# Ordering a mixer's attention steps by pairs of heads, and weighing both heads of a pair in one bank

**Profile.** The page is one execution under the profiler, slowest core; times in us unless marked ns, Lnnn a source line. Parts: engine busy times, 40 slices in busy tenths (PEclk is TensorE's granted clock), DMA queues, the critical chain, the costliest instruction groups (busy, mean ns, idle before and its releaser), DMA issues. The chain is left out here.

```text
span 3766.4 us, 58660 instructions
## 1 busy us (share of the span) xinstructions
PE 3642.5 (97%) x24921; PEld 3014.7 (80%) x24921; DVE 2162.8 (57%) x3353; ACT 1537.2 (41%) x2423; POOL 335.0 (9%) x325
## 2 busy tenths in 40 slices
PE   7999899999999999999999998999999998999998
PEld 4887688888888888878888777777888777778887
DVE  4734766455466444465227776755367867644375
ACT  3224633111354322354226435643266436633364
POOL 0030220000000000000000005410000015310000
PEclk9999999999999999999999999999999999999999
DMA  5530013333212111122323311113232311022231
GB/s 194 176 109 5 7 46 112 124 123 123 87 62 69 62 57 65 65 79 90 100 89 101 91 56 35 28 46 101 79 111 90 91 47 31 20 90 79 90 101 67
DMA packets 262767, 301.24 MB, mean 80 GB/s; under 512 B 9371, under 2 KB 229426, under 8 KB 262514
## 3 DMA queue, kind: packets, MB, share of 16 engines
q1 hardware_dynamic: 260433, 293.41, 24.3%
q10 hardware_dynamic: 2080, 4.19, 0.3%
HBM read 284.14 MB, written 2.10 MB: 76 GB/s over the span
## 5 line engine op out<-in xcount | busy, mean ns | idle before, releaser
L536 PE MATMUL banks<-h_halves,w_halves 128*128 128x512 f32 x3708 | 1370.8, 370 | 14.1 <-DVEq L428 10.6
L538 PE MATMUL banks<-h_halves,w_halves 128*128 128x512 f32 x3708 | 1365.0, 368 | 0.0
L540 PE MATMUL banks<-h_halves,w_halves 128*128 128x512 f32 x3708 | 1359.6, 367 | 0.0
L536 PEld LDWEIGHTS banks<-h_halves,w_halves 128*128 128x128 f32 x3708 | 699.0, 189 | 146.8 <-issue 13.8
L540 PEld LDWEIGHTS banks<-h_halves,w_halves 128*128 128x128 f32 x3708 | 697.5, 188 | 118.5
L538 PEld LDWEIGHTS banks<-h_halves,w_halves 128*128 128x128 f32 x3708 | 698.7, 188 | 115.6 <-issue 1.4
L263 DVE TENSOR_TENSOR w_halves<-work,w_halves 128x2048 fp32r<-128x2048 f32 (+1 forms) x212 | 482.5, 2276 | 486.0 <-ACT w_halves L258 485.9
L258 ACT ACTIVATE w_halves<-work 128x2048 fp32r<-128x2048 f32 (+1 forms) x212 | 401.8, 1895 | 387.4 <-PE banks L540 363.6
L258 ACT ACTIVATE h_halves<-kept 128x512 fp32r<-128x512 f32 (+1 forms) x520 | 332.8, 666 | 282.3 <-PE banks L540 235.6
L263 DVE TENSOR_TENSOR h_halves<-kept,h_halves 128x512 fp32r<-128x512 f32 (+1 forms) x514 | 356.8, 735 | 137.4 <-ACT h_halves L258 136.3
L1130 DVE SCALAR_TENSOR_TENSOR kept<-kept 128x512 f32<-128x512 f32 x280 | 189.8, 749 | 9.9 <-DMA kept<-in_mod_w 9.9
(11 more groups left out here) (415 smaller groups left out, 4685.3 us busy)
## 6 DMA issues: line engine op xcount, KB each, us to landing
work<-in_w_ff SPq DMA_DIRECT2D x64, 1024.0 KB, 5.3
work<-in_ffn_w_in SPq DMA_DIRECT2D x44, 1024.0 KB, 5.1
kept<-in_mod_w SPq DMA_DIRECT2D x40, 1024.0 KB, 5.1
work<-in_odd_w_in SPq DMA_DIRECT2D x24, 1024.0 KB, 5.2
work<-in_w_in SPq DMA_DIRECT2D x24, 1024.0 KB, 5.2
work<-in_ffn_w_out SPq DMA_DIRECT2D x16, 1024.0 KB, 5.3
work<-in_even_w_in SPq DMA_DIRECT2D x13, 1024.0 KB, 5.3
work<-in_odd_w_out SPq DMA_DIRECT2D x8, 1024.0 KB, 5.3
```

The lines of the kernel that those rows point to most:

```text
L536: nc.tensor.matmul(o, low[:, k - a, fc], rh[:, tc], start=opens, stop=False, skip_group_check=shared)
L538: nc.tensor.matmul(o, high[:, k - a, fc], rl[:, tc], start=False, stop=False, skip_group_check=shared)
L540: mm = nc.tensor.matmul(o, high[:, k - a, fc], rh[:, tc], start=False, stop=(k == K - 1), skip_group_check=shared)
```

**Old kernel.**

- median of 3 runs: 3773.4 us (3767.73 to 3790.59)
- profiled execution: 3768.21 us, its span 3766.4 us
- mean granted TensorE clock: 0.989
- TensorE (PE) busy: 3642.5 us, 97%
- VectorE (DVE) busy: 2162.8 us, 57%
- ScalarE (ACT) busy: 1537.2 us, 41%
- weighing matmuls of both mixers (L3400): 384 records

**Task.**

```python
def diff_attention(q, k, v, lam_q1, lam_k1, lam_q2, lam_k2, subln_w, layer_idx):
    ...
    def block(args):
        q_blk, blk = args
        s = jnp.einsum("bqmd,bkmd->bmqk", q_blk, kf)
        qpos = blk * Q_BLOCK + jnp.arange(Q_BLOCK)
        dist = jnp.abs(qpos[:, None] - kpos[None, :]).astype(f32)
        p = jax.nn.softmax(s - slopes[:, None, None] * dist, axis=-1)
        p = p.reshape(B, H, 2, Q_BLOCK, S)
        a = p[:, :, 0] - lam * p[:, :, 1]
        return jnp.einsum("bhqk,bkhe->bqhe", a, vf)
    ...
# gated_deltanet, per direction: chunk_gated_delta solves a unit triangular system
# of 64 x 64 in each chunk and carries a 64 x 64 state over 8 chunks
```

**Patch.** The steps are ordered by pairs of heads: for each pair and each block of queries the even head's step and then the odd one's. The slots in which steps begin stay as they were. Only the odd step weighs: it issues the four matmuls of both heads, in turn, the even head into rows 0 to 63 of the bank's columns and the odd head into rows 64 to 127; one copy of 128 rows takes both out. The waits are restated for the new order, that of the stack loads among them: a buffer is free once the last step of the head two before has its scores.

```diff
-    weigh_bank = lambda hh: core.ps[hh, 7, 2 * P:3 * P]
+    weigh_bank = core.ps[:, 7, 2 * P:3 * P]
...
-    steps = [(h, i) for h in range(6) for i in range(4)]
+    steps = [(2 * b + e, i) for b in range(3) for i in range(4) for e in range(2)]
...
-    begins = [LV * h + 2 * i + 2 for h, i in steps]
+    begins = [LV * (s // 4) + 2 * (s % 4) + 2 for s in range(N)]
+    weighed_before = lambda s: sum(1 for n in range(1, N, 2) if begins[n] + 4 <= begins[s] + 3)
...
+    def odd_step(t, lag):
+
+        s = step_at(t, lag)
+        return s if s is not None and s % 2 else None
...
                 if h >= 2:
-                    sp.wait_ge(scored, 8 * (h - 1))
+                    sp.wait_ge(scored, 2 * steps.index((h - 2, 3)) + 2)
...
             def turn_step(s, part):
                 if part == 0:
                     pe.wait_ge(subtracted, s + 1)
-                    if s:
-                        pe.wait_ge(out_done, s)
+                    if weighed_before(s):
+                        pe.wait_ge(out_done, weighed_before(s))
...
             def weigh(s):
-                h, i = steps[s]
                 pe.wait_ge(turned_copied, 2 * s + 2)
                 for j in range(4):
-                    mm = nc.tensor.matmul(weigh_bank(half(h)), pl.vt_diff[:, j * DIFF_W + h * HD:j * DIFF_W + (h + 1) * HD],
-                                          pl.at[s % 2][:, cc(j)], start=(j == 0), stop=(j == 3))
+                    for n in (s - 1, s):
+                        h, i = steps[n]
+                        mm = nc.tensor.matmul(weigh_bank[half(h)], pl.vt_diff[:, j * DIFF_W + h * HD:j * DIFF_W + (h + 1) * HD],
+                                              pl.at[n % 2][:, cc(j)], start=(j == 0), stop=(j == 3))
                 mm.then_inc(weighted, 1)
...
-                    for s, work in ((step_at(t, 4), weigh), (step_at(t, 3), lambda s: turn_step(s, 0))):
-                        if s is not None:
-                            work(s)
+                    if odd_step(t, 4) is not None:
+                        weigh(odd_step(t, 4))
+                    if step_at(t, 3) is not None:
+                        turn_step(step_at(t, 3), 0)
...
                 if part == 0 and s >= 2:
-                    act.wait_ge(weighted, s - 1)
+                    act.wait_ge(weighted, s // 2)
...
             def out(s):
                 h, i = steps[s]
-                act.wait_ge(weighted, s + 1)
-                nc.scalar.activation(u2(core, 4 + h // 2)[half(h), cc(i)], weigh_bank(half(h)), ACT.Copy).then_inc(out_done, 1)
+                act.wait_ge(weighted, s // 2 + 1)
+                nc.scalar.activation(u2(core, 4 + h // 2)[:, cc(i)], weigh_bank, ACT.Copy).then_inc(out_done, 1)
...
-                if step_at(t, 4) is not None:
-                    out(step_at(t, 4))
+                if odd_step(t, 4) is not None:
+                    out(odd_step(t, 4))
```

**Effect.** Slower: a run takes 0.76% more time than it did.

The changed kernel takes 3802.1 us as the median of 11 runs (3794.4 to 3832.2), the kernel before, on the same chips, 3772.6 us (3767.5 to 3790.6). The ratio is 1.0076, with a 95% interval of 1.0058 to 1.0094: slower by about 29 us. The profiled executions differ by 27 us, 3793.6 against 3766.4 us of span.

What follows compares the result with a forecast made beforehand. The prediction took TensorE to set the pace in the middle of a mixer; 14 us from overlapped weighing plus 2 us from fewer copy waits made 16 us saved, so 3757 us, with a range of 3742 to 3776 us.

Steps and rivals of the forecast that it cites:

- work taken from TensorE there should shorten the stage nearly by its length: Middle of a mixer stage: TensorE, busy 36.77 of 40 us, sets the pace, so removed weighing shortens the stage.
- the last stretches of a mixer: Mixer's last slots: they only drain the chain of states; 2 pairs of 12 counted as lost at each end.
- 14 us were forecast: Weighing in both mixers: at most 26 us fall away, 17 us without the ends, and 80% of that, 14 us.
- the stretch at 0.50 in the first head: Mixer's first slots: VectorE and the loads set the pace and the clock falls to 0.50, so pairs there count as lost.
- The halves overlap: Weighing matmuls: two column halves run side by side, 16 records in 1.09 us, so the second head comes free.
- The waits for copies: Evictions on ScalarE halve from 48 to 24; TensorE waited 4.5 us for them, half of that goes, 2 us.
- The late stacks: Stack loads of heads 2 to 5 in each mixer: 5 us late each, TensorE stands 40 us, kernel takes 3797 us.

**Why the prediction was wrong.**

**The main cause.** The prediction was 3757 us, 16 us faster; the kernel took 3802.1 us, where the one before took 3772.6 us. The changed kernel is slower because TensorE is granted half its clock in each of the first four heads of both mixers, where before that happened only in the first: the mean clock of a mixer went from 0.97 to 0.88, the period of a head from 32.4 us to between 35.8 and 37.3 us, and the two mixers together from 405.5 to 425.8 us. With the order of before and only the even steps' weighing cut to a quarter the kernel lost as much: 3805.1 us, 1.0096 of the time of the kernel before on the same chip. With the changed kernel weighing the even heads a second time for nothing, the loss was gone: 3776.3 us, a ratio of 1.0005. So what costs is the time that the weighing left empty on TensorE. It costs where a wait takes its place: in the fifth head a slot lost its weighing too, but TensorE waited there for no more than 0.43 us, and the clock stayed at 1.00.

**The step that failed: "work taken from TensorE there should shorten the stage nearly by its length".** It was read from TensorE's busy share, 36.77 of 40 us. But that share is a mean over slots with different limits. A head has seven slots, one for each level of its inverse, and two of them lost their weighing. In the slot of level 3 of the second head the stretch from the state products to the next turning matmuls takes 3.68 or 3.69 us whether TensorE weighs for 1.09 us there, for 0.43 us, not at all, or for 1.09 us with 1.03 us of matmuls that compute nothing ahead: VectorE's results end it. In the slot of level 6, 0.48 of 1.09 us came through. In the last stretches of a mixer, which the prediction had mostly written off, 2.4 us came through. At an undisturbed clock that is, as an estimate, 4 x 0.48 + 2.4 = 4.3 us a mixer, 9 us in both, where 14 us were forecast.

**What turned the sign: the clock was taken as given.** The prediction saw the stretch at 0.50 in the first head and put it down as a place where nothing is won, with VectorE and the loads setting the pace. In the row that it read TensorE was busy for 4.00 of 4.00 us and the DMA share was 0.01: TensorE at half its clock set the pace there. The prediction didn't ask what kept the clock at 1.00 in the other heads. TensorE's work did, narrowly: in the second head, among matmuls on 32x32 tiles, it already waited 0.40 and 0.97 us for VectorE with a weighing between. Without it the waits are 0.40, 1.01 and 0.97 us close together, and the clock falls around the last of them. No single wait there is longer than about a microsecond. In the first mixer three periods of heads cost 12.4 us, against 2.4 us won at its end.

**The halves overlap, as forecast.** Both heads' 16 records take 1.09 us, as one head's 8 did.

**The waits for copies: forecast 2 us won, measured none.** TensorE waited 4.5 us for them before and 4.7 us after, ten times in both; the copies that fell away were never waited for.

**The late stacks: named as the strongest way to the other side, with 40 us.** The changed kernel shows one such wait in each mixer, 0.97 and 0.54 us, both in the fourth head. There they stand among the waits ahead of the clock's fall and may have a part in it. The falls in the first three heads have no such wait ahead, and the kernel with only the even steps' weighing cut fell in all four heads without one. So they are not the main cause. The order by pairs alone did cost 0.66%, but with matmuls that compute nothing in the slot of level 3 it took 3768.6 us against 3769.2 us for the old order with the same filler. So what the order loses, it loses through the clock, and it disappears with it. The two losses don't add: the order alone 0.66%, the weighing cut alone 0.96%, the whole change 0.76%.

**What stays open.** Why the order alone moves the falls of the clock (in its first mixer none in the first head behind the opening slots, and a long one in the fourth) although TensorE's work and waits are nearly those of before, no run shows. The changed kernel that weighed the even heads again has the same order and lost nothing. Which of the two emptied slots of a head matters more is not shown either, as no run filled one alone in the changed kernel. And the medians differ by about 29 us, the mixers of the profiled executions, which are among the fastest, by 20 us; that the rest lies in further falls of the clock in the slower runs fits their lower mean clocks (0.966 in the slowest, 0.978 in the profiled one), but no trace shows it.

**What to carry to other kernels.**

Before work is taken from TensorE in a stage of short matmuls and short waits, look at what ends each stretch and at the granted clock of that stage: where another engine sets the pace the work was free, and it may be what holds the clock up. A saving that leaves TensorE waiting can cost more than the work did. A few matmuls that compute nothing, placed exactly in the wait, cost less here than the falls of the clock: they took the reordered kernel from 1.0066 to 0.9971 of the time of the kernel before. No run put them into the changed kernel, so whether its overlapped weighing would then be worth anything isn't shown. Judge such a change by the granted clock by stretch, not by the busy time, which rose here from 3642.5 to 3655.3 us because the same matmuls ran slower.

**What the runs showed of the hardware.**

- Waits of 0.40, 1.01 and 0.97 us, with small matmuls between them, were followed by a granted clock of 0.50. With 0.40 and 0.97 us and one 1.09 us group of 128-row matmuls between, it stayed at 1.00 in the second head of the kernel before; in the first head it fell behind waits of 0.95 and 0.37 us, with such a group ahead of them.
- More matmuls that compute nothing, 12 groups of 1.03 us, made the kernel before faster: 0.9978 of its time (0.9963 to 0.9993), with the mixers at 201.2 and 201.3 us where they took 203.0 and 202.5 us.
- When the matmuls of two heads did not alternate, the two column halves still overlapped in part: 16 records, 8 of one half and then 8 of the other, took 1.53 to 1.58 us at the full clock, less than twice the 1.09 us of 8. Alternating them brought about 0.45 us more.
